# A small projection multiplied at the start of the kernel instead of behind its gate, through a DRAM scratch

### What is the reference?

```
h = rms_norm(x, mix_norm_g[i])
z = h @ w_in[i]                                   # first layer, 14 strips of 512 columns
...                                               # mixers, w_out, w_up, conv, w_down
gate = jax.nn.sigmoid(rms_norm(x, ple_norm_g[i]) @ w_ple_gate[i])
x = x + gate * (p[i].astype(x.dtype) @ w_ple_proj[i])
```

### Which lines change?

The projection becomes one layer proj1 of four groups ahead of in1a. Its four strips go to four pairs of PSUM banks; DVE copies each to SBUF, and POOL stores it into a DRAM scratch proj_rows (4 stores of 512 KB). After down1, ACT loads all of it back with one transfer of 2 MiB, in the place where it loaded p. The gate becomes one layer gate1 of four strips, whose last four groups run the first 128 tokens ahead of the others (lead=4).

x and p come with channels on partitions (x_cols, p_cols), prepared with the inputs, so PE turns neither. x with tokens on partitions is still needed for the residual; it is loaded as well, one strip behind each of the first four weight loads of in1a. The ten filler products and the turns of x are gone from PE's list.

```diff
+        "proj1": Layer(2, 1, unrolled=True, rows="all"),
         "in1a": Layer(1, g16, unrolled=True, rows="all"),
...
-        "gate1a": Layer(1, g16, unrolled=True, rows="all"),
-        "proj1a": Layer(1, 1, unrolled=True, rows="all"),
-        "gate1b": Layer(1, g16, unrolled=True, rows="all"),
-        "proj1b": Layer(1, 1, unrolled=True, rows="all", late=True, lead=1),
+        "gate1": Layer(2, g16, unrolled=True, rows="all", late=True, lead=4),
...
@@ SyncE
                             sp.wait_ge(lo_made, layer.group(i, s, j) + 1)
                             sp.dma_start(w_raw[:, slot, :, :], source[name](i, s, j)).then_inc(w_full[slot], 16)
+                            if name == "proj1" and (i, s) != (0, 0):
+                                for k in {1: (0,), 2: (1,), 3: (2, 3)}[2 * i + s]:
+                                    load_x(k)
+                            if name == "in1a" and s == 0 and j < 4:
+                                load_rows(j)
@@ GpSimd
-            pool.wait_ge(S["x_ready"], 3)
+            for k in range(4):
+                pool.wait_ge(evac_done, 2 + k + 1)
+                pool.dma_start(proj_rows[:, :, strip_cols(k)], proj_made[:, :, strip_cols(k)]).then_inc(S["proj_stored"], 16)
@@ ScalarE, first layer
-                if (n, j) in ((0, 0), (0, 2)):
-                    x_hi(2 + j // 2)
-                if (n, j) in ((0, 1), (0, 3)):
-                    k = j // 2
+                if (n, j) in ((0, 2), (0, 4)):
+                    k = j // 2 - 1
+                    act.wait_ge(rows_loaded[k], 32)
...
-                if (n, j) == (0, 4):
+                if (n, j) == (0, 5):
                     std(IN1)
@@ ScalarE, gate
+            wait("proj_stored", 64)
+            act.dma_start(proj_back, proj_rows).then_inc(S["proj_loaded"], 16)
...
+                if (n, j) == (3, 6):
+                    embed_half_squares(0)
...
+            stream("gate1", side=gate1_side, evac=gate_out)
             preload(ACT.Sqrt)
+            embed_half_squares(1)
@@ VectorE
+            def to_store(layer, i, s, ps, _):
+                k = 2 * i + s
+                strip_used(layer, i, s)
+                V.tensor_copy(proj_made[:, :, strip_cols(k)], PS[:, 2 * k:2 * k + 2, :]).then_inc(evac_done, 1)
...
-                if (n, j) == (0, 3):
+                if (n, j) == (0, 4):
                     wait("row_sq", 2)
                     whole_mean(IN1, 2)
-                if (n, j) == (0, 4):
+                if (n, j) == (0, 5):
                     rstd_diag(IN1)
@@ TensorE
-            turn_x(0)
-            for _ in range(10):
-                M(PS[:, 0, 0:P], ones[:, :], ident[:, :], start=True, stop=True)
-            turn_x(1)
+            stream("proj1", blocks_of(ps_in))
```

More of the change, by code:

```diff
@@ L349, in two_block_kernel @@
     x_loaded = [sem(f"x_loaded{k}") for k in range(4)]
+    rows_loaded = [sem(f"rows_loaded{k}") for k in range(2)]
     w_full = [sem(f"w_full{i}") for i in range(RING)]
@@ L728, in x_hi, with proj1_side @@
             def x_hi(k):
[L729 to L738, removed]
+                act.wait_ge(x_loaded[k], 16)
+                scaled_hi(x_cols[:, NB * k:NB * k + NB, :], "mix_norm_g", k)
+            wait("p_loaded", 16)
+            nc.scalar.activation(ps_in[:, :, 0:T], p_cols, ACT.Copy).then_inc(S["p_hi"], 1)
+            for slot in range(RING):
+                act.wait_ge(w_full[slot], 16)
+                act.wait_ge(w_used, slot + 1)
+                nc.scalar.activation(w_hi[:, slot, :, :], w_raw[:, slot, :, :], ACT.Copy).then_inc(hi_made, 1)
+                if slot == 1:
+                    wait("gain_loaded", 16)
+                    x_hi(0)
+            def proj1_side(n, j):
+                if n < 3:
+                    x_hi(n + 1)
+            stream("proj1", side=proj1_side)
             def in1_norm(n, j):
-                if (n, j) in ((0, 0), (0, 2)):
-                    x_hi(2 + j // 2)
-                if (n, j) in ((0, 1), (0, 3)):
-                    k = j // 2
+                if (n, j) in ((0, 2), (0, 4)):
+                    k = j // 2 - 1
+                    act.wait_ge(rows_loaded[k], 32)
                     for t in range(2):
@@ L1578, in gate1b_side @@
                     V.sem_inc(S["gate_vec_made"], 1)
[L1580 to L1583 removed]
+            stream("gate1", embed_half, side=gate1_side)
             wait("row_sq", 3)
@@ L1588, in _ @@
             rstd(MIX2)
[L1589 removed]
+            in2_opening = norm_start("in2", scale_m, shift_m, "gate1")
             def gla_decay(h):
@@ L1806, in pair @@
                         c_first = first(2 * i + s) if first else 0
-                        pe.wait_ge(evac_done, n + 1)
+                        if name == "proj1":
+                            bank = 2 * n
+                        else:
+                            pe.wait_ge(evac_done, 3 if (name, s) == ("in1a", 0) else n + 1)
                         for j in range(layer.G):
@@ L1911, in blocks_of, with project_first, by @@
                 return lambda c: tile[:, c, :]
+            def project_first(layer):
+                def by(e, w, begin, end):
+                    for t in range(2):
+                        for k in range(GK):
+                            ins = M(PS[:, t, :], ps_in[:, k, e * T + t * P:e * T + (t + 1) * P], w[:, 0, k, :],
+                                    start=begin and k == 0, stop=end and k == GK - 1)
+                    return ins
+                wait("p_hi")
+                pe.wait_ge(hi_made, 1)
+                by(0, w_hi, True, False)
+                wait("p_ready")
+                by(1, w_hi, False, False)
+                pe.wait_ge(lo_made, 1 + RING)
+                by(0, w_lo, False, True).then_inc(w_used, 1)
             def turn_normed(name, q):
@@ L1984, in in1_norm @@
                 ps = spare("in1a", n)
-                if n == 0 and j in (0, 2):
-                    turn_x(2 + j // 2)
                 if (n, j) == (0, 1):
-                    wait("consts", 2)
+                    wait("consts", 3)
                 if (n, j) == (0, 6):
+                    pe.wait_ge(evac_done, 2 + layers["in1a"].n0)
                     wait("diag_made")
```

223 lines of the change are left out of this document (98 added, 125 removed).

### Where does the old version spend its time?

One profiled execution on the slowest core, in us unless ns is written; L12 is line 12 of the kernel. 1 busy time (PEld: TensorE's weight loads), 2 busy tenths in 40 slices (PEclk: granted clock), 3 DMA queues, 4 the chain that ended last, 5 costly groups with the idle time before them and its releaser, 6 DMA issues.

```text
span 2441.5 us, 35082 instructions
## 1 busy us (share of the span) xinstructions
PE 2420.7 (99%) x12856; PEld 2082.9 (85%) x12856; DVE 1784.5 (73%) x2397; ACT 1162.4 (48%) x1348; POOL 123.8 (5%) x230
## 2 busy tenths in 40 slices
PE   9999999999999999999999999999999999999998
PEld 7888888888888888888888888888888888888887
DVE  5878776699898888677656777756677777777644
ACT  6554455444444444444445445455544444444443
POOL 0000000000000000011002000000000000000000
PEclk9999999999999999999999999999999999999999
DMA  7877775688888888789864555565666666668765
GB/s 257 267 243 248 235 221 190 199 270 289 281 281 291 275 281 274 264 313 310 274 195 142 165 167 164 171 205 156 198 189 188 182 192 187 188 188 274 252 196 166
DMA packets 260929, 551.20 MB, mean 226 GB/s; under 512 B 17216, under 2 KB 18544, under 8 KB 260704
## 3 DMA queue, kind: packets, MB, share of 16 engines
q1 hardware_dynamic: 229344, 442.55, 57.0%
q0 software_dynamic: 28096, 102.82, 13.4%
q10 hardware_dynamic: 3392, 4.50, 0.6%
HBM read 547.68 MB, written 2.13 MB: 225 GB/s over the span
## 4 chain that ended last, share of the span: by engine, by line
PE 94%; DVE 3%; ACT 1%; DMA 1%; issue 1%; SPq 0%; DVEq 0%; POOLq 0%; ACTq 0%
PE PS L1875 35%; PE PS L1882 18%; PE PS L1830 12%; PE PS L1831 12%; PE PS L1832 12%; DVE w_lo L1108 1%; PE PS L2187 1%; DMA mod_w<-in_w_mod_rows 1%; DVE mod_w L1088 0%; PE PS L1868 0%; ACT w_hi L583 0%; DMA xr<-in_x 0%; DVE xr L1712 0%; PE PS L1933 0%; PE PS L1944 0%
## 5 line engine op out<-in xcount | busy, mean ns | idle before, releaser
L583 ACT ACTIVATE w_hi<-w_raw 128x1024 fp32r<-128x1024 f32 x832 | 881.0, 1060 | 1090.4 <-PE PS L1882 556.5
L1108 DVE TENSOR_TENSOR w_lo<-w_raw,w_hi 128x1024 fp32r<-128x1024 f32 x832 | 1015.7, 1225 | 507.5 <-ACT w_hi L583 493.6
L1875 PE MATMUL PS<-xs,w_hi 128*128 128x512 f32 x3792 | 942.4, 393 | 0.0
L1875 PEld LDWEIGHTS PS<-xs,w_hi 128*128 128x128 f32 x3792 | 685.7, 189 | 125.8 <-issue 0.3
L1882 PEld LDWEIGHTS PS<-xs,w_lo 128*128 128x128 f32 x3840 | 515.6, 191 | 32.5
L1882 PE MATMUL PS<-xs,w_lo 128*128 128x256 f32 x3840 | 526.3, 282 | 0.0
L1830 PE MATMUL PS<-w_hi,hs 128*128 128x512 f32 x704 | 274.2, 390 | 0.0
L1832 PE MATMUL PS<-w_hi,hs 128*128 128x512 f32 x704 | 273.9, 389 | 0.0
L1831 PE MATMUL PS<-w_lo,hs 128*128 128x512 f32 x704 | 273.9, 389 | 0.0
L1088 DVE SCALAR_TENSOR_TENSOR mod_w<-mod_w,c_row 128x1024 f32<-128x1024 f32 x192 | 234.3, 1221 | 15.7 <-DMA mod_w<-in_w_mod_rows 15.5
L1830 PE MATMUL PS<-w_hi,xs 128*128 128x512 f32 x564 | 222.0, 394 | 4.1 <-DVE w_lo L1108 2.9
(11 more groups left out here) (303 smaller groups left out, 1387.0 us busy)
## 6 DMA issues: line engine op xcount, KB each, us to landing
w_raw<-in_w_up SPq DMA_DIRECT2D x352, 512.0 KB, 4.5
w_raw<-in_w_in SPq DMA_DIRECT2D x208, 512.0 KB, 4.3
mod_w<-in_w_mod_rows POOLq DMA_DIRECT2D x192, 512.0 KB, 6.2
w_raw<-in_w_down SPq DMA_DIRECT2D x176, 512.0 KB, 4.9
w_raw<-in_w_out SPq DMA_DIRECT2D x64, 512.0 KB, 4.3
w_raw<-in_w_ple_gate SPq DMA_DIRECT2D x32, 512.0 KB, 4.4
xr<-in_x SPq DMA_DIRECT2D x4, 512.0 KB, 8.6
w_raw<-in_w_ple_proj SPq DMA_DIRECT2D x4, 512.0 KB, 4.4
```

Source lines behind the costliest of these rows:

```text
L583: nc.scalar.activation(w_hi[:, slot, :, :], w_raw[:, slot, :, :], ACT.Copy).then_inc(hi_made, 1)
L1108: V.tensor_tensor(w_lo[:, slot, :, :], w_raw[:, slot, :, :], w_hi[:, slot, :, :].bitcast(F32), ALU.subtract).then_inc(lo_made, 1)
L1875: ins = M(PS[:, bank + b, :], w_hi[:, slot, k, b * P:(b + 1) * P], x(cs[k]), start=begin and k == 0, stop=end and k == GK - 1)
```

### How fast was the old version?

| | us |
|---|---|
| median of 3 executions | 2444.75 (2443.84 to 2445.16) |
| span of the profiled execution, first to last instruction | 2441.5 |
| PE busy in that span | 2420.7 |
| DVE busy | 1784.5 |
| ACT busy | 1162.4 |
| bytes moved | 551.20 MB, mean 226 GB/s |

### Faster or slower?

The edit hardly moved the run time (+0.28%).

| | before | after |
|---|---|---|
| median of 7 runs each | 2444.76 us (2443.44 to 2445.22) | 2451.41 us (2448.95 to 2454.17) |
| ratio, 95% interval | | 1.0028 (1.0018 to 1.0037) |
| profiled execution: span | 2441.5 us | 2450.2 us (own time 2451.76) |
| spreading of the diagonal on PE | 32.45 us | 50.24 us |

The changed kernel is slower by 6.65 us at the median; 2450.3 was forecast. The page answers to the earlier trace rows: PE has 56 matmuls fewer, the same busy time, and a smaller part of the chain.

The account below looks back on a forecast made before the run. PE, busy 99%, was taken to bound the kernel, with DMA setting the changed opening. Opening +17.4 and middle -11.9 gave +5.5 on 2444.75, so 2450.3 us; range to hold 8 in 10: 2444.0 to 2455.5.

Parts of the forecast that it names:

- The bytes: Opening: 512 KB units queued ahead of in1a's weights, 25.3 through the seventh, at 1.40 us each behind the ninth.
- First projection matmul: Opening: a trace sign, PE starting the projection near 8 us.
- Fifth weights: Opening: in1a's fifth weights land at 33.2 us, as unit 21 of 512 KB.
- Seventh: Opening: in1a's seventh weights land at 39.8 us, behind 25.3 units of 512 KB.
- Rival (a): Opening: stores take no time from loads; opening +10.1, sum -1.8, 2443.0 us. Chance 0.12.
- The chain to the diagonal: Opening: conversions and squares on ACT, then DVE work, take about 10.1 us after the seventh weights, ending at 49.9.
- The opening's shift: Spreading of the diagonal on PE moves from 32.5 to 49.9 us, costing 17.4; wrong if under 12 or over 22.
- The middle: Projection groups and turns of p leave, 11.3 us, and the gate's end gives 0.6: 11.9 us saved.
- The end of the gate: From the last gate matmul's issue to in2's first product 7.0 us, 0.6 less than before.
- rival (d): After down1: the load back starves the weights; +2 us, 2452.3. Chance 0.05.
- From there every engine's list is the one before, shifted: Behind the diagonal: no further cost in the opening beyond its 17.4 us.
- rival (c): Behind the diagonal: the clock falls after PE's pauses, adding 2.7 to 5.4 us; sum about +9.5, 2454.3. Chance 0.18.

Follow-up runs that it names:

- filler: The changed kernel with sixteen unread 128-column matmuls ahead of TensorE's wait for the diagonal; 2448.15 us.
- both_late: The changed kernel with projection stores behind the gate weights and broadcast row, and the diagonal spread in the second strip; 2447.13 us, ratio 1.0003.
- gap_diag0: The changed kernel with projection stores released after the second strip's third pass, diagonal still spread in the first strip; 2444.72 us, ratio 1.0000.
- quiet_diag0: The changed kernel with projection stores moved behind the first strip of the next layer, diagonal still spread in the first strip; 2448.49 us, ratio 1.0019.
- stores_late: The changed kernel with the four projection stores behind the gate weights, parameters and broadcast row on GpSimd's list; 2444.12 us, ratio 0.9999.
- diag_late: The changed kernel with the diagonal's wait and spreading moved from the first strip's group 6 to the second strip's group 1; 2443.39 us, ratio 0.9997.
- gate_alone: The kernel before with only the new gate layer; projection left out, a weight array loaded back instead; 2432.05 us, ratio 0.9948.

### Why was the prediction right?

**The bytes.** First projection matmul: 8 us forecast, 7.09 measured. Fifth weights: 33.2 forecast, conversion at 33.37. Seventh: 39.8, 40.18. From the ninth unit (16.97) on that is 1.42 us a unit against the 1.40 taken, and the DMA share stayed near 1.0 to 35 us. Rival (a), free stores, is out: moving the stores, and with them g_raw and par, brought the seventh weights 8.4 us earlier, of which g_raw and par explain 1.8 units, 2.5 us.

**The chain to the diagonal.** 10.1 us forecast; from 40.18 to 50.24 are 10.06. The opening's shift at this point was 17.8 us, 17.4 forecast.

**The middle.** 11.9 forecast; 12.0 in the trace, and 12.6 between the medians where it stood alone. The end of the gate took 6.92 us, 7.0 forecast. The load back was in flight for 8.8 us beside the weights, with no wait of PE in the gate but 0.34 us for the turn; rival (d) did not happen.

**The step that failed.** "From there every engine's list is the one before, shifted" does not hold: rival (c), the clock, came in addition. The shift is 17.8 at the diagonal and 20.56 at the gate block behind it (43.80 in the kernel before, 64.36 here), and the filler shows 3.3 us of the result to be the clock's. The price was near the lower bound that I had named, 2.7. The Trainium skill ("TensorE: Matmul & The Clock Gate", section "HAM oscillation — how this bites in real kernels") says that waits for DMA between bursts of matmuls bring the clock down again. This trace agrees: behind the pause of 4.11 us, at the end of a chain that late loads had held up, the clock was 0.50.

**Why the total came out near all the same.** By the traces 17.8 + 2.9 = 20.7 us are lost at the diagonal and behind it, 21.2 stand at the gate, 21.2 - 12.0 = 9.1 are left at in2, and 2450.2 - 2441.5 is +8.7 at the end. The median moved by 6.65 only. I had read the 3.25 us between before's span and its median as time around the span. In the later executions, those of before too, a time is 1.6 us above its span; so the profiled execution of before was itself about 1.65 us faster than its median (that of after was 0.35 slower than its own). That is inferred from the other runs, since the profiled one's own time was not listed. Without the clock's part the change would cost 3.4 us by the medians (filler against before), 2.1 less than the 5.5 that I summed; the clock's 3.3 filled that place. That the median came within 1.1 us of the forecast is in this part luck: a cost that the sum had at nothing stood in for a fault of the scale from span to median.

**What I had not seen** is what the experiments point to: pauses of PE in a stretch that DMA sets are where the bytes are paid, and taking one away moves the payment to the next.

What stays open: why the same kernel's executions differ by up to 8.3 us (both_late). The granted clock goes with it there, but which pause tips it was not separated. In gap_diag0 the profiled execution kept the clock at 1.00 behind a pause of 2.63 us and took 2441.88, 2.8 below its median; in quiet_diag0 it fell behind 2.44 us, and that execution too is 2.7 below its kernel's median. Other executions have no trace. Nor was the opening of after tried with the gate layer of before.

### What carries over to other kernels?

Count the bytes ahead of the load that someone waits for, all queues together, and multiply by the measured rate: that gave the times of the fifth and seventh weights to half a microsecond. When a wait is taken away in such a stretch, ask what was landing during it; two edits that gain alone need not gain together, so test the pair. A store that no one reads for a millisecond belongs just ahead of a stretch where the window of the DMA engines shows 0 GB/s, and here one strip later was already too late. A pause of TensorE costs more than its length when its clock falls behind it; cheap matmuls in the wait prevented that here.

### What was unexpected of the hardware?

- Loads and stores together moved 385 to 395 GB/s in after (15 to 35 us) and 414 in both_late (45 to 50 us, below), not less than the 388 of loads alone in the earlier trace rows. Loads alone reached 408 from 10 to 15 us of after.

```profile
45.00:50.00 5.00, 4.74 (x23) 3.83 (x22) 2.67 (x4) 2.39 (x5) 1.09 (x2) 1.00 1.05 414
```

- The length of a pause does not tell by itself whether the clock falls. It fell to 1.2 GHz behind pauses of 4.11 us (after) and 3.55 us (stores_late), but also behind 2.44 (quiet_diag0), 2.28 (after, at 30.81), 1.98 (diag_late, at 30.77) and 1.94 (gate_alone, at 385.50). It stayed at 2.4 GHz behind 2.63 us (gap_diag0), 2.01 (before) and the 0.99 us left behind the sixteen idle matmuls (filler). The lower level lasted some 3.4 us in stores_late and some 6 us in after.
- The same code in the mixer, at 384 us, kept its clock in one profiled execution and lost it in another (gate_alone). With the longer pause before it this moved the first matmul behind the gate's turn by 2.3 us (1199.26 against 1196.93).
